# A two-layer streaming encoder trunk: VectorE takes both halves of each tile's subtraction, ScalarE the gates of the one-hots

## The diff under test

VectorE subtracts both halves of each tile of the first pass, and GpSimd none; GpSimd's loop then only issues the gathers. VectorE's one-hots of four tokens come from one comparison of 512 columns and no longer carry the gates. ScalarE's `oneA` carries them instead: Relu(gate - gate x |iota - index|), one activation for each token instead of one for four, from a negated copy of the gates that one more activation per block makes. The rows that VectorE reduces per tile are spread anew over the tiles.

```diff
--- before.py
+++ after.py
@@ -136,9 +136,11 @@
     p, b = m // 2, place(m // 2)[0]
     if p < ROWS_FROM:
         return 0
+    if b is None:
+        return m % 2
     if b == NB - 1:
-        return 2
-    return 2 if m % 2 and b is not None and place(p)[1] in (-1, 0, 1) else 1
+        return 2 + (m % 5 == 2)
+    return 1 + (m % 2 and place(p)[1] in (-1, 0, 1, 14, 15))
 
 
 def rows_upto(m):
@@ -344,7 +346,7 @@
         bf = take(2 * PH * TOPK).rearrange("p (w q k) -> p w q k", w=2, q=PH)
         assert aligned(top[0]) - route_at >= 2 * DT
         gsum = take(PH)
-        sel = take(3 * P).rearrange("p (w t) -> p w t", w=3)
+        sel = take(4 * P).rearrange("p (w t) -> p w t", w=4)
         e_top = aligned(top[0])
         stage = take(NK * BLK).rearrange("p (h n t) -> p h n t", h=2, n=NK)
         qT = take(QH * T, e_top).rearrange("p (q t) -> p q t", q=QH)
@@ -467,7 +469,7 @@
         u_in = [[sem(f"u_in{i}{half}") for half in range(2)] for i in range(NU)]
         v_in = [sem(f"v_in{i}") for i in range(NV)]
         xh_ready, xl_ready = sem("xh_ready"), sem("xl_ready")
-        uh_ready, ul_ready, ul2_ready = sem("uh_ready"), sem("ul_ready"), sem("ul2_ready")
+        uh_ready, ul_ready = sem("uh_ready"), sem("ul_ready")
         half_done = sem("half_done")
         ge_out = sem("ge_out")
         vh_ready, vl_ready = sem("vh_ready"), sem("vl_ready")
@@ -571,7 +573,7 @@
                     for half in range(2):
                         ks = slice(4 * half, 4 * half + 4)
                         if m >= NU:
-                            sp_.wait_ge((ul_ready, ul2_ready)[half], i - NU + 1)
+                            sp_.wait_ge(ul_ready, 2 * (i - NU) + half + 1)
                         sp_.dma_start(uraw[m % NU][:, ks, :], ut[L, m][:, ks, :]).then_inc(u_in[m % NU][half], 16)
 
                 def load_qb(b):
@@ -593,8 +595,7 @@
 
                 def load_v(n):
                     if n < 2:
-                        sp_.wait_ge(ul_ready, (L + 1) * NK - 1 + n)
-                        sp_.wait_ge(ul2_ready, (L + 1) * NK - 1 + n)
+                        sp_.wait_ge(ul_ready, (L + 1) * 2 * NK - 2 + 2 * n)
                     elif n < NV:
                         sp_.wait_ge(routed, (L + 1) * (2 + NB))
                         sp_.wait_ge(sc_done, (L + 1) * 5)
@@ -704,16 +705,7 @@
                         pool.wait_ge(row_used, r - NUG + 1)
                     pool.indirect_dma_start(ug[r % NUG], None, table[:, :], bass.IndirectOffsetOnAxis(ap=index.bitcast(U32), axis=0)).then_inc(row_in[r % NUG], 16)
 
-                issued = 0
-                for m in range(NK):
-                    pool.wait_ge(uh_ready, 2 * (L * NK + m) + 2)
-                    tt(ul[m % 2][:, 4:8, :], uraw[m % NU][:, 4:8, :], uh[m % 2][:, 4:8, :].bitcast(F32), ALU.subtract).then_inc(ul2_ready, 1)
-                    if m >= 2 * ROWS_FROM - 1:
-                        upto = min(DOTS, rows_upto(m) + NUG)
-                        for d in range(issued, upto):
-                            row(d)
-                        issued = upto
-                for d in range(issued, 2 * DOTS):
+                for d in range(2 * DOTS):
                     row(d)
                 low_weights(L, PLE_0, PLE_T, wl1, wh1)
 
@@ -1084,7 +1076,7 @@
                         for k in ks:
                             for x_ in (xh, xl):
                                 mm(ps[:, j, 0:DT], uh[j][:, k, :], x_[:, k, :], start=(k == 0 and x_ is xh), stop=False)
-                        pe.wait_ge((ul_ready, ul2_ready)[half], i + 1)
+                        pe.wait_ge(ul_ready, 2 * i + half + 1)
                         for k in ks:
                             last = mm(ps[:, j, 0:DT], ul[j][:, k, :], xh[:, k, :], start=False, stop=(k == KD - 1))
                         last.then_inc(half_done, 1)
@@ -1478,6 +1470,7 @@
                 def turned(b):
                     act.wait_ge(selT_done, L * NB + b + 1)
                     av(sel[:, 1, :], ps[:, 2, P:2 * P], ACT.Copy, scale=-1.0)
+                    av(sel[:, 3, :], ps[:, 2, 0:P], ACT.Copy, scale=-1.0)
                     av(sel[:, 0:3:2, :], ps[:, 2, 0:3 * P].rearrange("p (w t) -> p w t", w=3)[:, 0:3:2, :], ACT.Copy).then_inc(selT_out, 1)
                     act.drain()
 
@@ -1489,7 +1482,10 @@
                         t = g * GT + j
                         av(oneA[:, g % 2, j, :], iota, ACT.Abs, bias=sel[:, 1, t:t + 1])
                     act.drain()
-                    av(oneA[:, g % 2], oneA[:, g % 2], ACT.Relu, bias=epst[:, 2:3], scale=-1.0).then_inc(hota_ready, 1)
+                    for j in range(GT):
+                        t = g * GT + j
+                        last = av(oneA[:, g % 2, j, :], oneA[:, g % 2, j, :], ACT.Relu, bias=sel[:, 0, t:t + 1], scale=sel[:, 3, t:t + 1])
+                    last.then_inc(hota_ready, 1)
 
                 def gates(b, g):
                     i = (L * NB + b) * GB + g
@@ -2158,8 +2154,10 @@
                             last.then_inc(routed, 1)
 
                 def low_u(m):
-                    dve.wait_ge(uh_ready, 2 * (L * NK + m) + 1)
-                    tt(ul[m % 2][:, 0:4, :], uraw[m % NU][:, 0:4, :], uh[m % 2][:, 0:4, :].bitcast(F32), ALU.subtract).then_inc(ul_ready, 1)
+                    for half in range(2):
+                        ks = slice(4 * half, 4 * half + 4)
+                        dve.wait_ge(uh_ready, 2 * (L * NK + m) + half + 1)
+                        tt(ul[m % 2][:, ks, :], uraw[m % NU][:, ks, :], uh[m % 2][:, ks, :].bitcast(F32), ALU.subtract).then_inc(ul_ready, 1)
 
                 x_g = ps[:, 6:8, :].rearrange("p a n -> p (a n)")
 
@@ -2179,10 +2177,8 @@
                         dve.wait_ge(selT_out, L * NB + b + 1)
                     if i > 1:
                         dve.wait_ge(gmat_done, i - 1)
-                    for j in range(GT):
-                        t = g * GT + j
-                        last = ts(oneB[:, s, j, :], iota, sel[:, 2, t:t + 1], sel[:, 0, t:t + 1], ALU.is_equal, ALU.mult)
-                    last.then_inc(hot_ready, 1)
+                    tt(oneB[:, s], iota.unsqueeze(1).to_broadcast([P, GT, P]),
+                       sel[:, 2, g * GT:(g + 1) * GT].unsqueeze(2).to_broadcast([P, GT, P]), ALU.is_equal).then_inc(hot_ready, 1)
 
                 for m in range(NK):
                     b, i = place(m // 2)
```

## The computation

```python
def block(xb):
    q = (xb @ wq).reshape(PEER_BLOCK, PEER_HEADS, 2, PEER_HALF)
    s = jnp.einsum('thsc,hskc->thsk', q, keys).astype(jnp.float32)
    top_s, top_i = lax.top_k(s, PEER_TOPK)
    cand = top_s[:, :, 0, :, None] + top_s[:, :, 1, None, :]
    best_s, best_c = lax.top_k(cand.reshape(PEER_BLOCK, PEER_HEADS, PEER_TOPK * PEER_TOPK), PEER_TOPK)
    i1 = jnp.take_along_axis(top_i[:, :, 0], best_c // PEER_TOPK, axis=-1)
    i2 = jnp.take_along_axis(top_i[:, :, 1], best_c % PEER_TOPK, axis=-1)
    e = (i1 * N_KEYS + i2).reshape(PEER_BLOCK, PEER_HEADS * PEER_TOPK)
    gate = jax.nn.softmax(best_s, axis=-1).reshape(PEER_BLOCK, PEER_HEADS * PEER_TOPK)
    hid = jnp.einsum('td,tkd->tk', xb, jnp.take(u, e, axis=0)).astype(jnp.float32)
    wgt = (gate * jax.nn.gelu(hid)).astype(xb.dtype)
    return jnp.einsum('tk,tkd->td', wgt, jnp.take(v, e, axis=0))
```

## Where the time went without the edit

| of before | value |
|---|---|
| median of 3 runs | 3714.28 us |
| profiled execution, its own time | 3718.94 us |
| its span in the profile, mean granted TensorE clock | 3717.1 us, 0.967 |
| TensorE busy (weight loads, which overlap) | 3524.6 us, 95% (3220.7 us, 87%) |
| VectorE busy | 2990.4 us, 80% |
| ScalarE busy | 1715.5 us, 46% |
| GpSimd busy | 1390.1 us, 37% |
| TensorE waiting for GpSimd's subtraction (L710) | 6.3 us in 2 waits |
| 1100 to 1200 us, last block of the first pass, layer 0: TensorE / VectorE / ScalarE / GpSimd busy | 100.00 / 95.94 / 76.96 / 77.40 us |
| one tile with one-hots there | 5.06 us |

### One profiled run, no edit

How to read it: one execution, slowest core, us unless ns; L and a number is a source line. 1 busy time by engine, 2 the same in 40 slices (tenths; PEclk the granted TensorE clock), 3 DMA queues, 4 the chain that set the end, 5 groups by cost and what they waited for, 6 DMA issues and landing times.

```text
span 3717.1 us, 66531 instructions
## 1 busy us (share of the span) xinstructions
PE 3524.6 (95%) x24958; PEld 3220.7 (87%) x24958; DVE 2990.4 (80%) x6367; ACT 1715.5 (46%) x3141; POOL 1390.1 (37%) x1032
## 2 busy tenths in 40 slices
PE   8989998899999999999898899999999999999997
PEld 7868898899999888888897779988999998888886
DVE  6865558888899899999577646598888998999885
ACT  4422313577767433333434223136868673333333
POOL 3200343444458433333242004344444584333331
PEclk9998999999999999999999979999999999999998
DMA  3200227778899999999221002377888999999972
GB/s 125 67 2 3 72 86 235 247 265 291 293 334 374 379 374 367 365 362 342 75 80 51 2 2 83 119 240 248 270 291 286 342 373 386 372 366 361 362 286 67
DMA packets 452318, 859.20 MB, mean 231 GB/s; under 512 B 35072, under 2 KB 261152, under 8 KB 450976
## 3 DMA queue, kind: packets, MB, share of 16 engines
q1 hardware_dynamic: 309376, 430.68, 33.4%
q0 software_dynamic: 92416, 336.17, 25.6%
q10 hardware_dynamic: 50208, 88.10, 6.5%
HBM read 763.92 MB, written 90.89 MB: 230 GB/s over the span
## 4 chain that ended last, share of the span: by engine, by line
PE 80%; DVE 14%; ACT 2%; DVEq 1%; issue 1%; DMA 1%; POOL 0%; ACTq 0%; SPq 0%
PE ps L1156 29%; PE ps L1086 13%; PE ps L752 10%; PE ps L1089 7%; PE ps L758 6%; PE ps L1123 4%; DVE m L2173 2%; DVE m L2184 2%; DVE m L2162 2%; PE ps L887 2%; DVE m L2057 2%; PE ps L773 2%; PE ps L897 1%; PE ps L900 1%; DVE m L2059 1%
## 5 line engine op out<-in xcount | busy, mean ns | idle before, releaser
L1156 PE MATMUL ps<-m,m 128*128 128x512 f32 x4608 | 1064.1, 393 | 7.8 <-DVE m L2224 7.8
L1156 PEld LDWEIGHTS ps<-m,m 128*128 128x128 f32 x4608 | 866.3, 188 | 205.5 <-issue 8.8
L1086 PE MATMUL ps<-m,m 128*128 128x384 f32 x4096 | 824.4, 343 | 0.4 <-ACT m L1456 0.4
L1086 PEld LDWEIGHTS ps<-m,m 128*128 128x128 f32 x4096 | 718.7, 191 | 1.5 <-issue 1.5
L705 POOL DMA_INDIRECT m<-in_v,m x320 | 368.2, 1151 | 676.3 <-DVE ps L2236 543.9
L1556 ACT ACTIVATE m<-m 128x1024 fp32r<-128x1024 f32 x256 | 271.0, 1060 | 588.1 <-PE ps L1156 581.0
L1089 PE MATMUL ps<-m,m 128*128 128x384 f32 x2048 | 447.6, 340 | 55.8 <-DVE m L2162 49.4
L752 PE MATMUL ps<-m,m 128*128 128x272 f32 x3648 | 474.3, 291 | 27.4 <-ACT m L1228 19.1
L752 PEld LDWEIGHTS ps<-m,m 128*128 128x128 f32 x3648 | 465.9, 190 | 30.9 <-issue 25.0
L705 POOL DMA_INDIRECT m<-in_u,m x320 | 372.0, 1163 | 294.1 <-DVE m L2173 233.2
L710 POOL TENSOR_TENSOR m<-m,m 128x512 fp32r<-128x512 f32 x256 | 347.1, 1357 | 352.3 <-ACT m L1456 347.2
(11 more groups left out here) (290 smaller groups left out, 4348.1 us busy)
## 6 DMA issues: line engine op xcount, KB each, us to landing
m<-in_ut SPq DMA_DIRECT2D x512, 256.0 KB, 4.3
m<-in_v SPq DMA_DIRECT2D x256, 512.0 KB, 6.7
expert_inputs<-m ACTq DMA_DIRECT2D x256, 192.0 KB
m<-expert_inputs SPq DMA_DIRECT2D x256, 192.0 KB, 8.2
gate_matrix<-m ACTq DMA_DIRECT2D x64, 512.0 KB, 4.5
m<-gate_matrix SPq DMA_DIRECT2D x64, 512.0 KB, 6.2
m<-in_w_in SPq DMA_DIRECT2D x44, 512.0 KB, 3.8
m<-in_wq SPq DMA_DIRECT2D x32, 512.0 KB, 3.8
```

The source lines that it names most:

```text
L1086: mm(ps[:, j, 0:DT], uh[j][:, k, :], x_[:, k, :], start=(k == 0 and x_ is xh), stop=False)
L1156: last = mm(ps[:, 2 * t + a, :], lhs[s][:, t * BLK:(t + 1) * BLK], rhs[s][:, a * 512:(a + 1) * 512], start=(n + w == 0), stop=(n == NK - 1 ...
```

## Timing with the edit

Faster: a run takes 1.2% less time than it did.

The changed kernel takes 3674.91 us, the median of 4 runs (3668.23 to 3680.88), against 3716.95 us before (4 runs, 3712.39 to 3721.96). The ratio is 0.9884, 95% interval [0.9863, 0.9905]: 42 us or 1.2% faster. The forecast was 3700 us, 3682 to 3724; the sign is right, the size is not.

A forecast was written before the change was run, and what follows sets the result against it. TensorE was taken to bound the first pass, waiting mainly for VectorE; half of 10 us per layer in one-hot tiles, 6.3 us for GpSimd's halves and a few early us made some 14 us, giving 3700 us, between 3682 and 3724.

The forecast's parts named there:

- TensorE sets the pace and stands still mainly for VectorE's subtraction: First pass: TensorE bounds it and waits mainly for VectorE's subtraction of the first halves, 49.4 us in 39 waits.
- GpSimd's subtraction slows VectorE's: First pass: VectorE's subtraction, 975 ns beside GpSimd's, takes about 610 ns without it; both halves 1.22 us, 0.25 over today.
- Half of the row sums move to later tiles: First-pass tiles without one-hots: half of VectorE's row sums there go to later tiles; no separate size given.
- a few us of the early ones: Early first-pass tiles, where routing fills VectorE: a few us of TensorE's waits go, part of some 14 us.
- What reaches the end is waiting: Nearly all VectorE work saved is off the path; only TensorE's shorter first-pass waits count, some 14 us together.
- the 6.3 us for GpSimd's halves: First pass: TensorE's direct waits for the second halves that GpSimd subtracted, 6.3 us, go entirely.
- VectorE loses about 40 us per layer: First pass: VectorE saves 0.5 us in 96 one-hot tiles and pays 0.25 in 32 others, about 40 us per layer.
- Half of 10 us per layer in the one-hot tiles: First-pass tiles with one-hots: about half of TensorE's 10 us of waiting per layer goes.
- ScalarE comes to 4.5 us of a 5.06 us tile: Fullest first-pass tiles: four Relus for one add some 0.6 us, ScalarE rises from 3.9 to 4.5 us, under TensorE's pace.
- The way to the slower side: VectorE, awaiting ScalarE's second conversion, runs less far ahead; 0.5 us more on 26 early tiles and block changes: 3735 us; 0.18.

## Afterwards

### Why the forecast had the sign and not the size

The first pass of a layer is cut here into four stretches: the early one up to the first of the three moments at which TensorE turns a routed table (`sel`), the two between these turns, and the last one. Tiles with one-hots begin behind the first turn.

The main cause: in the first pass VectorE had too much to do in some tiles, and TensorE stood still there and, after some of these waits, ran at a lower clock. Two things relieved it. Seven row sums of 1.22 us left the tiles ahead of the first turn of each layer, where VectorE was 92% busy: with the old spread put back alone into the changed kernel, that stretch is 132.8 us instead of 123.3, and the kernel takes 3691.30 us instead of 3674.91. This spread pays only where VectorE has room: put alone into the kernel before, it costs 19 us. And the one-hots of four tokens take 0.69 us of VectorE instead of 1.36: alone this gave 26 us (3690.37 against 3716.26 us). The move of the subtraction gives about as much by itself (3687.59 us), but the two don't add up. The spread and the one-hots together, without the move of the subtraction, take 3671.32 us, as fast as the whole change.

- **"TensorE sets the pace and stands still mainly for VectorE's subtraction": right.** That wait fell from 49.4 to 29.1 us. The 38.2 us that the profiled execution lost all lie in the two first passes, and the second pass gained nothing, as was forecast.
- **"GpSimd's subtraction slows VectorE's": right, and it reached further than was said.** Without GpSimd's, the subtraction of 512 columns takes 0.686 us, not the 0.61 that halving the 1.219 us of 1024 columns suggested, since the time is not in proportion to the columns. Both together take 1.30 us of VectorE (332.1 us over 256 tiles), 0.32 over the 0.975 of before and not 0.25. But VectorE's one-hots also got shorter, from 417 to 344 ns each, and with only this edit its whole busy time stayed at 2989 us although it did 256 more subtractions. With the halves moved and GpSimd given two short operations per tile, together about as long as the old one, that nobody waits for, the one-hots rose to 475 ns and the kernel to 3777.41 us from 3687.59. The Trainium skill, page "SBUF — State Buffer", section "Who interferes with whom", states that VectorE's `tensor_scalar` can enter a two-port mode and then contends with GpSimd for a shared port pair, that its `tensor_tensor` with both inputs in SBUF contends with a GpSimd operation that reads SBUF, and that on trn2 `tensor_reduce` never contends. The traces agree in which operations got longer: the one-hot `tensor_scalar` from 344 to 475 ns, a routing `tensor_tensor` of 1024 columns from 1225 ns in the changed kernel to 1455 beside the old subtraction (the eight between 740 and 1320 us), the reduction 1220 ns in both. In which mode the one-hots ran, no run here shows.
- **"Half of the row sums move to later tiles": seen, and priced far too low. This is the step that failed.** The sum had "a few us of the early ones", some 3 of its 14 us, for both layers together. VectorE has 7 instead of 14 row sums ahead of the last routing step of the first block, 8.5 us less in each layer, and the early stretches lost 11.8 and 12.1 us, 23.9 in sum; with the old spread put back 9.5 and 10.3 us of that return. Where an engine is 92% busy and holds up the next, its work is to be counted at least one for one.
- **"What reaches the end is waiting", some 14 us: too small for other reasons too.** The terms don't add up to 14: half of 10 us in each of two layers and the 6.3 us for GpSimd's halves are already 16.3, so the one-hot tiles seem to be counted for one layer. And waits cost more than was said. The waits for the subtractions, GpSimd's included, fell by 26.6 us, and TensorE's busy time by another 15.4, with the same matmuls. After a wait of 3.35 us eight matmuls took 2.63 us instead of 1.55; waits were priced at their length alone.
- **"VectorE loses about 40 us per layer": the number is right, partly by luck.** It lost 77.1 us in all. But the subtractions cost 82.6 us and not 64, the one-hots gave 128.8 us and not 144, and the 31 us by which its other work got shorter were not in the sum; these errors nearly cancel.
- **"Half of 10 us per layer in the one-hot tiles": somewhat small.** Between the turns 15.9 us went over both layers, and these stretches came close to TensorE's own pace (it is 99% busy there). The last stretch gave 2.7 us back in layer 0: a tile with three row sums meets a late gather there. With the old spread put back, the last stretches of the two layers are 7.9 us shorter in sum, so the row sums that moved are not free where they went.
- **"ScalarE comes to 4.5 us of a 5.06 us tile": too low, without consequence.** The four Relus take 484 ns each (317.5 us over 192 groups, 1.65 us), 0.9 us more per tile and not 0.6. ScalarE is 95% busy in the last block (19.1 of 20 us), and TensorE never waited for it there. An edit that adds more than the remaining 5% to ScalarE in these tiles can be expected to cost time; no run tried it.
- **The way to the slower side** was VectorE running less far ahead, since it waits for ScalarE's second conversion. It does wait (19.3 us in all), but no stretch ahead of the last became longer. What really could have made the change slower was not named: the spread, which by itself costs 19 us.

The late gather in the last stretch, from the timeline of the changed kernel (the rows of VectorE and TensorE around it):

```profile
1118.96 0.08 DVE L2171 DVE_READ_ACCUMULATOR2_ANT m<- 128x1 f32 x1
...
1119.29 1.55 PE L1078 MATMUL ps<-m,m 128*128 128x384 f32 x8
...
1120.78 1.22 DVE L2171 CUSTOM_DVE_ANT_0 m<-m,ps 128x1024 f32<-128x1024 f32 x1 [1.74 <-DMA m<-in_u,m]
...
1121.93 1.29 DVE L2160 TENSOR_TENSOR m<-m,m 128x512 fp32r<-128x512 f32 x2
...
1122.67 0.97 PE L1081 MATMUL ps<-m,m 128*128 128x384 f32 x4 [1.83 <-DVE m L2160]
...
1124.84 2.67 PE L1078 MATMUL ps<-m,m 128*128 128x384 f32 x8
```

VectorE waits 1.74 us for a gathered row, is late with the subtraction, TensorE idles for 1.83 us, and its next eight matmuls take 2.67 us instead of 1.55. This stretch is 185.2 us long; with the old spread and otherwise the same kernel it is 180.6.

What stays open: with the halves moved alone, VectorE is as busy as before in sum, and TensorE still waits 18 us less for the subtractions (37.7 us against 55.7, GpSimd's 6.3 included). Before, a single subtraction beside GpSimd took up to 3.33 us, and afterwards never more than 0.75; that such long ones, falling in the full tiles, made the waits is my reading, and no run isolates it.

### What to carry to other kernels

Where one engine is nearly full in some stretch and another waits for it, price every edit by stretch: work that leaves that stretch counts in full (here 8.5 us of work per layer were worth 9.5 and 10.3 us), work that arrives elsewhere costs little in a stretch with room (7.9 us in both layers against 19.8 gained), and in one without room it can cost more than it brought. Edits that free the same engine don't add up: the move of the subtraction gave 29 us, the cheaper one-hots 26, and both together 25. Moving work from GpSimd to VectorE can be free, since GpSimd's operation had already lengthened VectorE's: here 256 more subtractions left VectorE's busy time where it was.

### What the hardware showed that was not expected

- A wait of TensorE can cost more than its length: 3.35 us idle, then eight matmuls in 2.63 us and four in 1.38 instead of 1.55 and 0.85, at a granted clock of 0.61. A wait of 1.83 us was followed by 2.67 us for eight. But a wait of 1.98 us was followed by 1.64 us for eight at a granted clock of 1.00: the length of a wait alone doesn't tell its price.
- GpSimd's drain ahead of gathers is dear. With one drain per tile behind an operation of 0.74 us, the next gather was issued 4.55 to 7.17 us later, and the kernel took 4060.97 us instead of 3687.59. The same kernel with two operations of about 0.6 us and no drain took 3777.41.
- VectorE's one-hot `tensor_scalar` of 128 columns takes 344 ns on the mean alone, 417 beside the old subtraction of GpSimd, and 475 beside two short operations. One `tensor_tensor` comparison of 512 columns takes 687 ns, or 729 beside the old subtraction. The row sums show it within one operation: 32 of them with both inputs in SBUF took 1225 ns on the mean in a kernel without GpSimd's subtraction and 1547 with it, and those with one input in PSUM 1216 and 1219.
